# Expert rounds of 128 slots: gate and up splits one unit further ahead, down product in plain fp32

**Profile.** The page is one execution under the profiler, slowest core; times in us unless marked ns, Lnnn a source line. Parts: engine busy times, 40 slices in busy tenths (PEclk is TensorE's granted clock), DMA queues, the critical chain, the costliest instruction groups (busy, mean ns, idle before and its releaser), DMA issues. The chain is left out here.

```text
span 2537.7 us, 40915 instructions
## 1 busy us (share of the span) xinstructions
PE 2197.5 (87%) x16631; PEld 1849.3 (73%) x16631; DVE 1325.5 (52%) x1865; ACT 955.1 (38%) x1502; POOL 427.7 (17%) x461
## 2 busy tenths in 40 slices
PE   5998496999899999998995778989599898899993
PEld 4987365658899999998983566677367666688882
DVE  5566655664422222235575666644355655655546
ACT  4333034663422122214331246633344544544443
POOL 0037232541000000000064233610100000000002
PEclk8999698999899999998998899999799999999996
DMA  6331673943131223122315620011766877847645
GB/s 223 87 97 35 154 225 105 314 134 100 50 82 53 80 78 83 51 58 66 89 30 119 194 64 1 1 59 43 255 201 222 297 246 247 282 151 239 215 141 198
DMA packets 370843, 340.68 MB, mean 134 GB/s; under 512 B 90593, under 2 KB 339887, under 8 KB 369647
## 3 DMA queue, kind: packets, MB, share of 16 engines
q1 hardware_dynamic: 354447, 279.26, 36.2%
q10 hardware_dynamic: 11520, 41.95, 5.1%
q0 software_dynamic: 4704, 17.04, 1.7%
HBM read 287.42 MB, written 50.79 MB: 133 GB/s over the span
## 5 line engine op out<-in xcount | busy, mean ns | idle before, releaser
L2852 DVE TENSOR_TENSOR w_lo<-w_raw,w_hi 128x2048 fp32r<-128x2048 f32 (+1 forms) x138 | 306.5, 2228 | 156.3 <-ACT w_hi L2690 155.9
L2690 ACT CAST w_hi<-w_raw 128x2048 fp32r<-128x2048 f32 (+1 forms) x138 | 255.1, 1856 | 46.0 <-PE ps L2622 29.3
L2590 PE MATMUL ps<-w_hi,h_hi 128*128 128x512 f32 (+1 forms) x528 | 203.5, 385 | 20.6 <-DVE w_lo L2852 20.6
L2590 PE MATMUL ps<-w_lo,h_hi 128*128 128x512 f32 (+1 forms) x528 | 198.1, 375 | 0.0
L2590 PE MATMUL ps<-w_hi,h_lo 128*128 128x512 f32 (+1 forms) x528 | 197.9, 375 | 0.0
L3134 PE MATMUL ps<-ffn_h_hi,w_hi_ffn 128*128 128x320 f32 x704 | 161.6, 311 | 5.5 <-DVE ffn_h_lo L379 4.2
L3134 PE MATMUL ps<-ffn_h_lo,w_hi_ffn 128*128 128x320 f32 x704 | 161.4, 310 | 0.0
L3134 PE MATMUL ps<-ffn_h_hi,w_lo_ffn 128*128 128x320 f32 x704 | 161.2, 310 | 0.0
L1882 DVE TENSOR_REDUCE tm<-ps 128x1 f32<-128x768 f32 (+1 forms) x140 | 111.7, 818 | 48.8 <-PE ps L1778 30.1
L2590 PEld LDWEIGHTS ps<-w_hi,h_hi 128*128 128x128 f32 x528 | 100.4, 190 | 49.9 <-issue 22.7
L571 PE MATMUL ps<-w_hi_in,h_hi 128*128 128x454 f32 x320 | 122.3, 382 | 4.6 <-DVE w_lo_in L153 3.1
(11 more groups left out here) (480 smaller groups left out, 5177.9 us busy)
## 6 DMA issues: line engine op xcount, KB each, us to landing
w_raw<-in_moe_w_gu SPq DMA_DIRECT2D x186, 512.0 KB, 5.1
w_raw<-in_moe_w_down SPq DMA_DIRECT2D x41, 1024.0 KB, 6.9
G_decay<-in_ada_w ACTq DMA_DIRECT2D x54, 512.0 KB, 4.7
w_ahead<-in_ffn_w_gu SPq DMA_DIRECT2D x44, 512.0 KB, 5.2
slots_h<-tm SPq DMA_DIRECT2D x14, 1024.0 KB, 11.2
slots_y<-tm SPq DMA_DIRECT2D x13, 1024.0 KB, 11.2
w_ahead<-in_ffn_w_down SPq DMA_DIRECT2D x16, 704.0 KB, 4.7
oA<-in_ada_w ACTq DMA_DIRECT2D x20, 512.0 KB, 4.9
```

The source lines that it names most:

```text
L2590: mm = pe.matmul(ps[:, bank, 0:2 * columns(u)], x[:, k, tile * P:(tile + 1) * P], gate_up(wt, u, k), start=(k == 0 and n == 0), stop=(k == ...
L2690: act.copy(part(whi, n), raw_piece(n)).then_inc(s["w_hi"], 1)
L2852: dve.tensor_tensor(part(wlo, n), raw_piece(n), part(whi, n).bitcast(F32), ALU.subtract).then_inc(s["w_lo"], 1)
```

**Timings so far.**

| what | value |
|---|---|
| median of 3 runs | 2539.66 us (2537.64 to 2545.15) |
| span of the profiled execution | 2537.7 us |
| PE busy | 2197.5 us (87%) |
| DVE busy | 1325.5 us (52%) |
| ACT busy | 955.1 us (38%) |
| split of expert weights, ACT (L2690) | 255.1 us, 138 times |
| split of expert weights, DVE (L2852) | 306.5 us, 138 times |
| one 128 round | 2126 to 2191 us of the span |

**Computes.**

```python
def moe_swiglu(h, router, w_gu, w_down):
    B, T, D = h.shape
    hf = h.reshape(B * T, D)                       # 640 tokens in all
    logits = (hf @ router).astype(jnp.float32)
    top_v, top_i = lax.top_k(logits, TOP_K)        # 2 of 8
    wts = jax.nn.softmax(top_v, axis=-1)
    gate = jnp.sum(jax.nn.one_hot(top_i, N_EXP, dtype=jnp.float32) * wts[..., None], axis=-2)
    g, u = jnp.split(jnp.einsum('nd,edf->nef', hf, w_gu), 2, axis=-1)   # D 1024, F 1408
    act = jax.nn.silu(g) * u * gate[..., None].astype(h.dtype)
    return jnp.einsum('nef,efd->nd', act, w_down).reshape(B, T, D)
```

**Patch.** In 128 rounds the `g` pieces of unit 1 are split at the start of the round, and those of unit u + 2 in unit u. The `d` pieces are split no more: the down product multiplies `act_plain`, an unsplit copy that ScalarE makes of the activations, by the raw piece in plain fp32. A raw `d` buffer is free when its down product is done. A 128 round so counts 11 split pieces instead of 17. Other rounds keep their order.

```diff
@@ -2258,7 +2258,7 @@
...
             h_few = blk[:, 4 * D + 512:5 * D].rearrange("p (c q) -> p c q", c=KC)
-            a_few = sb("act_few", [P, 2, 2, SMALL])
+            act_plain = sb("act_plain", [P, 2, 2, P])
             ahi = sb("act_hi", [P, 2, 2, BLK], F32R)
@@ -2293,9 +2293,9 @@
...
             REGION = (0, 3, 1, 4, 2)
-            PER = {"tiles": {128: 6, 192: 12, 256: 12}, "split_tiles": {128: 6, 192: 6, 256: 12}, "groups": {128: 2, 192: 3, 256: 4},
+            PER = {"tiles": {128: 6, 192: 12, 256: 12}, "split_tiles": {128: 0, 192: 6, 256: 12}, "groups": {128: 2, 192: 3, 256: 4},
                    "split_groups": {128: 2, 192: 2, 256: 4}, "blocks": {128: 16, 192: 32, 256: 32}, "stores": {128: 16, 192: 48, 256: 16},
-                   "pieces": {128: NP, 192: NP, 256: NP}, "units": {128: NU, 192: NU, 256: NU}, "rounds": {128: 1, 192: 1, 256: 1}}
+                   "pieces": {128: 2 * NU - 1, 192: NP, 256: NP}, "units": {128: NU, 192: NU, 256: NU}, "rounds": {128: 1, 192: 1, 256: 1}}
             BEFORE = {name: [sum(per[c] for c in SIZES[:r]) for r in range(STATIC + 1)] for name, per in PER.items()}
@@ -2303,6 +2303,24 @@
...
                 return PER[name][256] * r + (BEFORE[name][STATIC] + PER[name][256] * ahead + off)
+            def splits_of(c):
+                if c != 128:
+                    return list(range(NP))
+                order_ = [at("g", 0, 0), at("g", 0, 1), at("g", 1, 0), at("g", 1, 1)]
+                for u in range(NU - 1):
+                    order_ += next_pieces(u)
+                return order_
+            def next_pieces(u):
+                return [n for n, (kind, v, _) in enumerate(ORDER) if kind == "g" and v == u + 2]
+            def rank(r, n, ahead=0):
+                c = next_size(r) if ahead else size(r)
+                return count("pieces", r, splits_of(c).index(n) + 1, ahead)
@@ -2430,16 +2448,17 @@
-                if is_first(r) and n < 0:
+                kind, u, _ = ORDER[n]
+                if size(r) == 128 and kind == "d":
+                    eng.wait_ge(s["dn"], count("units", r, u + 1))
                     return
-                eng.wait_ge(s["w_hi"], count("pieces", r, n + 1))
-                eng.wait_ge(s["w_lo"], count("pieces", r, n + 1))
-                if isinstance(r, int) and size(r - 1 if n < 0 else r) == 192:
-                    kind, u, _ = ORDER[n % NP]
+                eng.wait_ge(s["w_hi"], rank(r, n))
+                eng.wait_ge(s["w_lo"], rank(r, n))
+                if size(r) == 192:
                     if kind == "g":
-                        eng.wait_ge(s["gu"], tile_count(r - 1 if n < 0 else r, u, 1))
+                        eng.wait_ge(s["gu"], tile_count(r, u, 1))
                     else:
-                        eng.wait_ge(s["dn"], count("units", r - 1 if n < 0 else r, u + 1))
+                        eng.wait_ge(s["dn"], count("units", r, u + 1))
             with stage(nc, names) as (block, s):
@@ -2585,7 +2604,7 @@
...
                             if k == 0 or k == 4 and u < NU - 1:
-                                pe.wait_ge(s["w_lo"], count("pieces", r, at("g", u, k // 4) + 1))
+                                pe.wait_ge(s["w_lo"], rank(r, at("g", u, k // 4 if u < NU - 1 else 0)))
                             for n, (x, wt) in enumerate(((hhi, whi), (hhi, wlo), (hlo, whi))):
@@ -2611,7 +2630,11 @@
...
                         pe.wait_ge(s["a_lo"], unit_done(r, u))
-                        pe.wait_ge(s["w_lo"], count("pieces", r, at("d", u) + 1))
+                        if c == 128:
+                            q = raw_slot[at("d", u)]
+                            pe.wait_ge(s[f"raw{q}"], count_raw(q, r, landed[at("d", u)]))
+                        else:
+                            pe.wait_ge(s["w_lo"], rank(r, at("d", u)))
                         if u == 0 and not is_first(r):
@@ -2619,7 +2642,12 @@
...
                                 for half in range(2):
-                                    mm = pe.matmul(ps[64 * half:64 * half + 64, 6, :], a_few[:, u % 2, b], down_rows_raw(u, b, half),
+                                    mm = pe.matmul(ps[64 * half:64 * half + 64, 6, :], act_plain[:, u % 2, b, 0:SMALL], down_rows_raw(u, b, half),
+                                                   start=st, stop=sp_)
+                                continue
+                            if c == 128:
+                                for half in range(2):
+                                    mm = pe.matmul(ps[:, 4 + half, :], act_plain[:, u % 2, b, :], down_rows_raw(u, b, half),
                                                    start=st, stop=sp_)
@@ -2702,6 +2730,9 @@
...
                             act.wait_ge(s["dn"], count("units", r, u - 1))
+                        if c == 128:
+                            act.copy(act_plain[:, u % 2, 0:blocks_of(u)], act_turned(c, u, tile)).then_inc(s["a_lo"], 1)
+                            return
                         act.copy(act_place(ahi, u, tile), act_turned(c, u, tile)).then_inc(s["a_hi"], 1)
@@ -2719,8 +2750,16 @@
...
                         coming = len(groups(next_size(r)))
+                        if c == 128:
+                            split(r, at("g", 1, 0))
+                            split(r, at("g", 1, 1))
                         for u in range(NU - 1):
                             gate(r, u, order[0])
+                            if c == 128:
+                                for n in next_pieces(u):
+                                    split(r, n)
+                                take(r, u, 0)
+                                continue
                             split(r, 3 * u + 2)
@@ -2848,7 +2887,7 @@
...
                     def split(r, n, ahead=0):
-                        dve.wait_ge(s["w_hi"], count("pieces", r, NP * ahead + n + 1))
+                        dve.wait_ge(s["w_hi"], rank(r, n, ahead))
                         dve.tensor_tensor(part(wlo, n), raw_piece(n), part(whi, n).bitcast(F32), ALU.subtract).then_inc(s["w_lo"], 1)
@@ -2860,11 +2899,13 @@
...
                         c = size(r)
+                        if c == 128:
+                            return
                         if few(c, tile):
...
                                 dve.wait_ge(s["dn"], count("units", r, u - 1))
-                            dve.tensor_copy(a_few[:, u % 2, 0:blocks_of(u)], act_turned(c, u, tile)).then_inc(s["a_lo"], 1)
+                            dve.tensor_copy(act_plain[:, u % 2, 0:blocks_of(u), 0:SMALL], act_turned(c, u, tile)).then_inc(s["a_lo"], 1)
                             return
```

**Outcome.** Run time stayed within half a per cent, down by 0.24%.

The changed kernel takes 2535.88 us, median of 20 runs (2526.49 to 2545.96), against 2542.56 us (2536.52 to 2550.64, 20 runs) for the kernel before. The ratio is 0.9976, 95% interval [0.9966, 0.9987]: faster, by 0.24%, some 6 us. The prediction was 2527.5 us from 2539.66 us, 12 us faster.

The account below looks back on a forecast made before the run. The prediction put TensorE's path as the bound in the two 128-slot rounds, with weight transfers close below. Per round 9.8 + 1.5 - 4.6 = 6.7 us, twice 13.4, less 1.4, gave 12 us: 2527.5 us, range 2519 to 2537 us.

Parts of the forecast that it names:

- Splitting ahead removes nearly all of the 9.8 us per round that TensorE waited for low halves: In the two 128-slot rounds, splitting gate and up weights one unit further ahead should remove nearly all of this 9.8 us wait.
- the forecast 9.3 us: TensorE's time per unit in the 128-slot rounds after the change, forecast at about 9.3 us.
- The plain fp32 down product adds 4.6 us per round: In 128-slot rounds, a full unit's down product takes 3.44 us against 2.60 us, adding 4.6 us per round on TensorE's path.
- 1.4 us in all, for both rounds, for late loads and the copy behind the splits: Estimated 1.4 us deduction: held raw down pieces delay the next round's last loads; the activation copy waits behind splits.
- The net gain of 6.7 us per round: Per 128-slot round: 9.8 us of waits plus 1.5 us for the clock, less 4.6 us of down product, gives 6.7 us.
- 1.5 us per round for the clock: The first gate interval, 11.92 us at granted clock 0.83 after idle time, should shrink most, counted as 1.5 us more gain.
- Transfers as a limit: In 128-slot rounds, a unit's weights take 8.6 us at 365 GB/s, a limit not far below TensorE's new 9.3 us.

**Why the prediction was wrong in size.**

The prediction said faster by 12 us, 0.48%, and it is faster by 0.24%, some 6 us: right in direction, and twice too large in size. It gave a gain of over 0.3% a chance of 0.75, and a change within 0.3%, as it came, 0.19. The measured 2535.88 us lies just inside its range of 2519 to 2537 us, near the upper end, and that is partly luck: nearly all of what was gained came from the end of the rounds, which the sum did not have.

**Main cause of the outcome.** The change takes away the wait for low halves of weights that TensorE had in the units of the 128 rounds, but puts splits of weights that have not landed ahead of work that is ready. In the second 128 round of the changed kernel ScalarE reaches the two pieces of unit 2 right after the gate of unit 0; they land 5.2 and 3.7 us after it is ready for them, and the activation copy and the next gate stand behind them. TensorE idles 5.3 us and does its next product at the lower clock (6.45 instead of 3.59 us). With only the place of these splits and of the copy changed, and all bytes and all work the same, the two 128 rounds fell from 65.53 and 65.24 to 58.28 and 58.74 us, and the kernel took 2524.36 us, a ratio of 0.9928 to the kernel before. That is 13.7 us of the rounds that the queue order cost.

**Splitting ahead removes nearly all of the 9.8 us per round that TensorE waited for low halves: right for that wait.** In the changed kernel TensorE's own matmuls wait no more for low halves there, and from unit 2 on the gates lie 9.13 and 9.57 us apart instead of 10.55 and 10.56 us, close to the forecast 9.3 us. A small wait that the prediction did not name grew in exchange: VectorE splits both pieces of unit 1 ahead of its part of the gate of unit 0, and TensorE waits 2.2 us for that instead of 0.9 us.

**The plain fp32 down product adds 4.6 us per round: the right mechanism, a little too large.** From its start to the next instruction a full unit of it took 3.44 us, as forecast, but the three passes that it replaced took 2.72 us and not 2.60 us: the prediction had divided busy time by the count of records, where twelve records start 0.226 us apart. So it adds 0.72 us per full unit, 4.0 us per round. With this product alone, the splits left in their old places, the gates moved 0.7 us apart per unit and the kernel took 2541.77 us, a ratio of 1.0001 to before. It did not eat the gain: with half the weight bytes and the same product the rounds took 58.24 and 58.52 us.

**1.4 us in all, for both rounds, for late loads and the copy behind the splits: this step failed.** The prediction named the mechanism, the copy standing behind the splits of a piece that must first land, and took 0.7 us per round off for it. It measured 5.3 us of idle time and 2.9 us of slower work in the second 128 round, 8.2 us, and 4.4 and 2.8 us in the first. With the second piece of each unit split one unit later and the copy ahead of the split of the first piece, 7.25 us came back in the first and 6.50 us in the second 128 round, and TensorE kept a wait of 1.3 and 1.5 us for the late piece. The net gain of 6.7 us per round that the rest of the sum gave held as a net: from the gate of unit 0 to that of unit 5 the second 128 round took 51.4 us before, and 44.3 us with that better order, 7.1 us less. But in the changed kernel it took 50.8 us, 0.6 us less, and in the first 128 round 51.7 us instead of 51.3 us.

What the prediction missed is how the round starts. Three of its weight pieces have landed and a fourth is about to; the next loads leave only as the round before ends (SyncE issues them from 2128.83 us on, for a round whose mark is at 2130.01 us), into full DMA engines (348 to 401 GB/s in the windows from 2130 to 2150 us). So the second piece of unit 2 is there 15.4 us into the round, while the copy is wanted after 12. The gate of the next unit stood in the same queue and was not looked at: with the copy alone moved between the two splits, TensorE waited 2.78 us for that gate instead, and the rounds took 63.26 and 63.11 us.

**1.5 us per round for the clock: the old loss went, a larger one came.** In the kernel before, the first nine matmuls after the 3.2 us wait at the round's start began 0.43 us apart, where later ones began 0.226 us apart. In the changed kernel these ran at the full clock, but the down product behind the idle 5.3 us did not: the clock was 0.64 and 0.68 in two windows of 5 us, which cost 2.9 us.

**The end of the round: not in the sum, and nearly all of what was gained.** From the gate of unit 5 to the first matmul of the next round the kernel before took 9.72 us and the changed one 7.97 us: the last down product no longer waits 1.74 us for the low halves of the activations. Without that idle time the clock holds as well (the 5 us from 2190 ran at 0.66 before, at 1.00 after), and the next round's first unit is 0.71 us shorter. With the 0.6 us from above this makes the 3.1 us gained with the second 128 round.

**Transfers as a limit: right as a warning, wrong as a mechanism.** The prediction set 8.6 us of bytes against 9.3 us of TensorE work per unit, and this held as a mean: with the better order the same bytes leave every interval from unit 2 on as short as half the bytes do. The limit acted through the two late pieces at the start, not through the rate.

**Not seen.** The two halves of the change, splits further ahead and raw down weights, need each other in the order that was tried. With the splits ahead alone and the down product in three passes on split weights, the kernel took 2547.56 us, a ratio of 1.0021 to before: the split of the down weights then also stands behind the late pieces, and TensorE idled 10.7 us in a round. Alone, one half gives nothing and the other loses.

**What to carry to other kernels.**

When a step is moved further ahead in an engine's queue, list what stands behind it there, and compare when its data land with when that later work is wanted; a mean of bytes against work does not show it, the first units of a stage do. Put work whose data are ready ahead of work that waits for a transfer. A load that waits for a buffer that a delayed product frees carries such a stall on into the transfers (a DMA share of 0.63 for 5 us here, without a further wait of TensorE).

**What the runs showed of the hardware.**

A plain fp32 product of 128 columns of weights by 512 leaves two records that start 0.43 us apart: the eight records of a unit take 3.59 us to the end of the last, 3.44 us to the start of the next instruction. The three-pass fp32r form of the same unit is 12 records 0.226 us apart, 2.72 us, so plain fp32 costs about a quarter more on TensorE and takes the splitting of these weights and activations from the other engines.

A stall of 5.3 us cost 2.9 us more in the work behind it, through the clock (0.64 granted), and one of 10.7 us was followed by products at half speed as well (0.52). The Trainium skill, "TensorE: Matmul & The Clock Gate", section "HAM oscillation — how this bites in real kernels", describes a kernel whose waits for transfers let the clock fall again and again; the trace agrees, with this drop once in each 128 round of the changed kernel (first down product 6.34 and 6.45 us).
